# Column halves for the last expert of a set, TensorE's last set written out, and the final combine split around the last down product

**Profiler page.** The page is one execution under the profiler, slowest core; times in us unless marked ns, Lnnn a source line. Parts: engine busy times, 40 slices in busy tenths (PEclk is TensorE's granted clock), DMA queues, the critical chain, the costliest instruction groups (busy, mean ns, idle before and its releaser), DMA issues.

```text
span 1199.8 us, 30287 instructions
## 1 busy us (share of the span) xinstructions
PE 971.5 (81%) x13366; PEld 720.3 (60%) x13366; DVE 397.7 (33%) x894; ACT 257.4 (21%) x632; POOL 91.7 (8%) x92
## 2 busy tenths in 40 slices
PE   9999999999887777777776777767777777777776
PEld 7887777777665555555554555545555555555554
DVE  5866446446322222222222222222222222222223
ACT  7546554453111010101111111101010101010100
POOL 0001443441000000000000000000000000000000
PEclk9999999999998898889989899898999898998989
DMA  8222224519999999999999999999999999999996
GB/s 318 101 70 71 71 80 202 211 71 374 428 426 426 426 428 429 429 429 428 429 428 428 429 428 429 428 429 428 428 428 428 428 429 428 428 428 428 428 428 261
DMA packets 36586, 427.33 MB, mean 356 GB/s; under 512 B 4032, under 2 KB 4160, under 8 KB 11584
## 3 DMA queue, kind: packets, MB, share of 16 engines
q1 hardware_dynamic: 36400, 426.47, 84.8%
q10 hardware_dynamic: 144, 0.26, 0.1%
HBM read 424.62 MB, written 2.10 MB: 356 GB/s over the span
## 4 chain that ended last, share of the span: by engine, by line
DMA 63%; PE 32%; DVE 2%; ACT 1%; issue 1%; SPq 0%; DVEq 0%
DMA ring<-w_gate 60%; PE bank L902 8%; PE bank L594 5%; PE bank L596 4%; PE bank L595 4%; DMA ring<-w_up 2%; PE bank L716 2%; PE bank L685 1%; PE bank L698 1%; PE bank L856 1%; PE bank L939 1%; PE bank L861 1%; PE bank L763 1%; PE bank L655 1%; ACT regions L1047 1%
## 5 line engine op out<-in xcount | busy, mean ns | idle before, releaser
L902 PE MATMUL bank<-ring,regions 128*32 128x128 f32 x8128 | 295.7, 306 | 185.8 <-DMA ring<-w_gate 163.9
L902 PEld LDWEIGHTS bank<-ring,regions 128*32 128x32 f32 x8128 | 254.1, 123 | 265.5 <-DMA ring<-w_gate 142.5
L1473 DVE TENSOR_TENSOR regions<-regions,bank 128x512 f32<-128x512 f32 x136 | 93.2, 687 | 355.7 <-PE bank L861 354.0
L939 PE MATMUL bank<-ring,regions 128*32 128x256 f32 x2048 | 123.8, 382 | 29.4 <-ACT regions L1143 26.4
L861 PE MATMUL bank<-regions 128*128 (+1 forms) x256 | 140.2, 675 | 1.3 <-DVE regions L1498 1.3
L1141 ACT ACTIVATE regions<-bank 128x128 f32<-128x128 f32 x64 | 17.7, 277 | 553.0 <-PE bank L902 553.0
L856 PE MATMUL bank<-regions 128*128 (+1 forms) x1024 | 131.5, 281 | 0.1
L856 PEld LDWEIGHTS bank<-regions 128*128 128x128 f32 x1024 | 119.2, 191 | 13.1 <-issue 12.9
L939 PEld LDWEIGHTS bank<-ring,regions 128*32 128x32 f32 x2048 | 66.0, 109 | 71.0 <-ACT regions L1143 43.2
L1498 DVE COPY regions<-bank 32x256 f32<-32x256 f32 x128 | 54.3, 424 | 113.5 <-PE bank L939 112.6
L1540 POOL TENSOR_TENSOR regions<-regions 128x512 f32<-128x512 f32 x17 | 18.2, 1068 | 879.7 <-PE bank L930 878.8
(11 more groups left out here) (171 smaller groups left out, 822.7 us busy)
## 6 DMA issues: line engine op xcount, KB each, us to landing
ring<-w_down SPq DMA_DIRECT2D x63, 2048.0 KB, 27.3
ring<-w_up SPq DMA_DIRECT2D x63, 2048.0 KB, 26.8
ring<-w_gate SPq DMA_DIRECT2D x62, 2048.0 KB, 26.1
ring<-w_pairs SPq DMA_DIRECT2D x24, 512.0 KB, 4.3
ring<-w_gate SPq DMA_DIRECT2D x4, 1024.0 KB, 7.4
ring<-w_pairs SPq DMA_DIRECT2D x8, 256.0 KB, 5.5
regions<-x SPq DMA_DIRECT2D x4, 512.0 KB, 11.1
ring<-w_pairs SPq DMA_DIRECT2D x2, 1024.0 KB, 6.0
```

The lines of the kernel that those rows point to most:

```text
L902: last = mm(bank[2 + e % 2][SLOTS * j:SLOTS * (j + 1), what * P:(what + 1) * P], xT[:, 0, k, SLOTS * e:SLOTS * (e + 1)], held_at(n)[:, k * ...
L939: last = mm(bank[6][SLOTS * q:SLOTS * (q + 1), 0:256], hiddenT[:, SLOTS * j:SLOTS * (j + 1)], held_at(n_down)[:, j * D + q * 256:j * D + ( ...
L1473: return ve.tensor_tensor(part, part, bank[b][:, :], ALU.add)
```

**Timings so far.**

| what | value |
|---|---|
| time, median of 3 runs | 1201.55 us (1201.44 to 1201.59) |
| time of the profiled execution | 1201.61 us |
| its span in the trace | 1199.8 us |
| TensorE matmul busy | 971.5 us (81%) |
| VectorE busy | 397.7 us (33%) |
| ScalarE busy | 257.4 us (21%) |
| HBM, mean over the span | 356 GB/s |
| chain that ended last | DMA 63%, PE 32% |

**Reference program.**

```python
def expert_block(args):
    xb, e = args
    return (jax.nn.silu(xb @ w_gate[e]) * (xb @ w_up[e])) @ w_down[e]

ys = lax.map(expert_block, (xs, block_exp)).reshape(P, D_)
out = jnp.zeros((N + 1, D_), F32).at[row_tok].add(ys.astype(F32) * row_gate[:, None])[:N]
...
x = x + hierarchical_moe(h, ...)      # x: 512 tokens x 1024 columns, float32
```

**Change tried.** The columns of w_down are stored so that the first 512 output columns of a matrix lie ahead of the second 512. The load of a set's last down matrix is issued as two loads of 1 MB with a semaphore each. Every down product is made in two halves of 4 x 128 columns, the first in bank 6 and the second in bank 4, and each half is copied to y_rows by itself. TensorE's loop ends one set earlier, and its last set is a copy of the loop's body that leaves out the gathers (it only counts their semaphore up), transposes the gated picks ahead of the hidden rows, and in the last expert runs the four combine matmuls of the first column half between the two halves of the down product. The final adds and stores run over the first half of the columns for all token tiles, then over the second. VectorE's and ScalarE's loops keep their order otherwise. counts_i has a third column with the number of sets that TensorE loops over.

```diff
--- before.py
+++ after.py
@@ -435,7 +439,15 @@
 
         def final_bank(t, half):
 
-            return (2 * t + half + 2) % 8
+            return ((2, 3, 7, 0), (1, 5, 6, 4))[half][t]
+
+        def y_place(e, at, half, q):
+
+            return y_rows[SLOTS * e:SLOTS * (e + 1), at, half * 512 + q * P:half * 512 + (q + 1) * P]
+
+        def y_psum(half, q):
+
+            return bank[(6, 4)[half]][SLOTS * q:SLOTS * (q + 1), 0:P]
 
         def mix_bank(g, i, half):
             return half if g == 1 and i == TILES - 1 else 7
...
@@ -524,6 +536,12 @@
 
             def load_loop(n, first_expert):
 
+                if n == SET_LOADS - 1:
+                    held, matrix = ring[:, LOOP_AT[n % LOOP_RING], :], source(n, first_expert + matrix_of(n)[0])
+                    sp.dma_start(held[:, 0:PIECE // 2], matrix[:, 0:PIECE // 2]).then_inc(half_down_in, 16)
+                    sp.dma_start(held[:, PIECE // 2:PIECE], matrix[:, PIECE // 2:PIECE]
+                                 ).then_inc(loop_in[n % LOOP_RING], 16)
+                    return
                 sp.dma_start(ring[:, LOOP_AT[n % LOOP_RING], :], source(n, first_expert + matrix_of(n)[0])
                              ).then_inc(loop_in[n % LOOP_RING], 16)
 
...
@@ -573,10 +591,10 @@
                 with sp.Fori(1, rounds) as r:
                     with sp.Fori(0, EXPERTS // SET) as s:
                         load_set(s * SET, r * EXPERTS + s * SET)
-            for t in range(TILES):
-                for half in range(2):
+            for half in range(2):
+                for t in range(TILES):
                     columns = slice(half * 512, (half + 1) * 512)
-                    sp.wait_ge(added, rounds * (2 * EXPERTS) + (2 * t + half + 3))
+                    sp.wait_ge(added, rounds * (2 * EXPERTS) + (TILES * half + t + 3))
                     sp.dma_start(out[t * P:(t + 1) * P, columns], resid[:, t, columns]).then_inc(out_stored, 16)
             sp.wait_ge(out_stored, 16 * 2 * TILES)
 
...
@@ -865,9 +883,14 @@
             passes = pe.value_load(counts_i[0:1, 0:1], min_val=ITERS, max_val=ITERS * MAX_ROUNDS)
             pe.wait_ge(first_half_in, 3 * 16)
 
-            def set_pass(sets, first_turn):
-
-                this, other = sets % 2, (sets + 1) % 2
+            def final_combine(half):
+
+                for t in range(TILES):
+                    combine(t, half, 0, to=final_bank(t, half))
+
+            def set_pass(sets, first_turn, past=0, final=False):
+
+                this, other = (1, 0) if final else (sets % 2, (sets + 1) % 2)
                 first_set = first_turn and sets == 0
                 for e in range(SET):
                     done = sets * SET + e
...
@@ -913,49 +936,63 @@
                                 pe.wait_ge(added, done * 2 + (half + 1))
                                 combine(e, half, this, to=COMBINE_BANK[half])
 
-                    def gather_next():
-                        if e == 0:
-                            pe.wait_ge(pick_done, sets + 2)
-                        pe.wait_ge(xT_done, done + 3)
-                        gather(e, pick[:, other])
-
-                    if not (first_set and e == 0):
-                        gather_next()
-                    pe.wait_ge(hidden_done, done + 1)
-                    tr(bank[4][:, 0:P], hidden, ident).then_inc(hiddenT_psum, 1)
-                    if e == SET - 1:
+                    def turn_spread():
                         pe.wait_ge(pickg_done, sets + 1)
                         pe.wait_ge(added, done * 2 + 4)
                         for t in range(TILES):
                             last = tr(bank[5][:, t * P:(t + 1) * P], pick_gated[:, t, :], ident)
                         last.then_inc(spread_psum, 1)
 
-                    pe.wait_ge(hiddenT_done, done + 1)
-                    wait_landed(n_down)
+                    def gather_next():
+                        if final:
+                            pe.sem_inc(gather_psum, 1)
+                            return
+                        if e == 0:
+                            pe.wait_ge(pick_done, sets + 2)
+                        pe.wait_ge(xT_done, done + 3)
+                        gather(e, pick[:, other])
+
+                    if not (first_set and e == 0):
+                        gather_next()
+                    if e == SET - 1 and final:
+                        turn_spread()
+                    pe.wait_ge(hidden_done, done + 1)
                     pe.wait_ge(y_done_act, done + 1)
                     pe.wait_ge(y_done_dve, done + 1)
-                    for j in range(FQ):
-                        for q in range(4):
-                            last = mm(bank[6][SLOTS * q:SLOTS * (q + 1), 0:256], hiddenT[:, SLOTS * j:SLOTS * (j + 1)],
-                                      held_at(n_down)[:, j * D + q * 256:j * D + (q + 1) * 256],
-                                      start=(j == 0), stop=(j == FQ - 1))
-                    last.then_inc(down_psum, 1)
+                    tr(bank[4][:, 0:P], hidden, ident).then_inc(hiddenT_psum, 1)
+                    if e == SET - 1 and not final:
+                        turn_spread()
+                    pe.wait_ge(hiddenT_done, done + 1)
+                    for half in range(2):
+                        if e == SET - 1 and not first_turn and half == 0:
+                            pe.wait_ge(half_down_in, past * 16 + 16)
+                        else:
+                            wait_landed(n_down)
+                        for j in range(FQ):
+                            for q in range(4):
+                                at = half * (PIECE // 2) + j * 512 + q * P
+                                last = mm(y_psum(half, q), hiddenT[:, SLOTS * j:SLOTS * (j + 1)],
+                                          held_at(n_down)[:, at:at + P], start=(j == 0), stop=(j == FQ - 1))
+                        last.then_inc((down_first, down_psum)[half], 1)
+                        if final and e == SET - 1 and half == 0:
+                            pe.wait_ge(spread_done, sets + 2)
+                            pe.wait_ge(xT_done, done + 1 + SET)
+                            pe.wait_ge(y_first_act, done + 1)
+                            pe.wait_ge(y_first_dve, done + 1)
+                            final_combine(0)
                     if first_set and e == 0:
                         gather_next()
 
             for s in range(RING // SET):
                 set_pass(s, True)
-            with pe.Fori(RING // SET, passes * 2) as s:
-                set_pass(s, False)
+            loop_sets = pe.value_load(counts_i[0:1, 2:3], min_val=2 * ITERS - 1 - RING // SET,
+                                      max_val=2 * ITERS * MAX_ROUNDS - 1 - RING // SET)
+            with pe.Fori(0, loop_sets) as s:
+                set_pass(s + RING // SET, False, s)
+            set_pass(loop_sets + RING // SET, False, loop_sets, True)
             pe.wait_ge(y_done_act, passes * ITER + 1)
             pe.wait_ge(y_done_dve, passes * ITER + 1)
-            pe.wait_ge(spread_done, passes * 2 + 1)
-            pe.wait_ge(added, passes * (2 * ITER) + 2)
-            for t in range(TILES):
-                if t == TILES - 1:
-                    pe.wait_ge(xT_done, passes * ITER + SET)
-                for half in range(2):
-                    combine(t, half, 0, to=final_bank(t, half))
+            final_combine(1)
 
 
         @block.scalar
...
@@ -1145,11 +1182,11 @@
                         act.wait_ge(spread_psum, sets + 1)
                         fn(spread.rearrange("p t s -> p (t s)"), bank[5][:, :], ACT.Copy
                            ).then_inc(spread_done, 1)
-                    act.wait_ge(down_psum, done + 1)
-                    for q in range(2):
-                        last = fn(y_rows[SLOTS * e:SLOTS * (e + 1), 1 - b, q * 256:(q + 1) * 256],
-                                  bank[6][SLOTS * q:SLOTS * (q + 1), 0:256], ACT.Copy)
-                    last.then_inc(y_done_act, 1)
+                    for half in range(2):
+                        act.wait_ge((down_first, down_psum)[half], done + 1)
+                        for q in range(2):
+                            last = fn(y_place(e, 1 - b, half, q), y_psum(half, q), ACT.Copy)
+                        last.then_inc((y_first_act, y_done_act)[half], 1)
 
 
         @block.vector
...
@@ -1493,11 +1531,11 @@
                         for half in range(2):
                             chunks = slice(4 * half, 4 * half + 4)
                             ve.tensor_copy(xT[:, 0, chunks, :], xT[:, 1, chunks, :]).then_inc(xT_moved, 1)
-                    dve.wait_ge(down_psum, done + 1)
-                    for q in range(2, 4):
-                        last = ve.tensor_copy(y_rows[SLOTS * e:SLOTS * (e + 1), 1 - b, q * 256:(q + 1) * 256],
-                                              bank[6][SLOTS * q:SLOTS * (q + 1), 0:256])
-                    last.then_inc(y_done_dve, 1)
+                    for half in range(2):
```

(41 more changed lines are left out.)

**Outcome.** Slower: a run takes 2.4% more time than it did.

The changed kernel takes 1229.95 us (median of six runs, 1227.52 to 1232.0) against 1201.33 us before (six runs): a ratio of 1.0236, 95% interval 1.0225 to 1.0247. It is 28.6 us slower, and the profiled execution took 1229.13 us, its span 1227.3 us instead of 1199.8 us. The predicted 1202.6 us missed it by 27 us.

The account below looks back on a forecast made before the run. The prediction took the loop to be bound by its loads until the last up matrix lands, with only the tail counting after. It summed 1201.55 + 0.8 (tail) + 0.3 (clock) = 1202.6 us, range 1200.9 to 1204.5.

Parts of the forecast that it names:

- The step that failed: TensorE's loop: bound by its loads until the last up matrix lands, so work changed in earlier sets moves nothing.
- The tail: After the last up product: VectorE's eight final adds wait behind the second copies, end 14.8 us after it, 0.8 us later.
- its own terms: After the last up product: second copies end at 8.6 us, VectorE's loop end takes 0.5 us, eight adds 0.70 us each.
- The stores: At the end of the kernel: the stores end 2.4 us after the last add.
- The clock: Last gate product: without gathers TensorE idles more, and a slow product at low clock pushes the up product by 0.3 us.
- The way to slower: Low clock from last up product through first combines: adds 1.4 us and 2 to 3 us more, 1205.5 us; slower 0.18.

**Why the prediction was wrong.**

**The main cause.** The change splits each down product in two, which adds 64 instructions for each expert, 256 for each set, to the body of TensorE's loop. At 1749 instructions a turn the loop is fetched from memory anew in every turn (nine blocks of 16 KB); at 1493, and still at 1621, nothing is fetched after the first turn. With the fetches the turn takes 60.65 us instead of 58.73 us, and the kernel 1229.95 us instead of 1201.33 us. The last gate matrix lands 25.6 us later than before, out of 27.5 us that the span grew. The kernel before with two sets in each turn of the loop, and the same instructions otherwise, took 1219.74 us; with the split products alone 1228.67 us; with half of these splits (1621 instructions a turn) 1203.02 us; and the whole change, with the products left whole in the loop, 1206.12 us.

**The step that failed** was the first one: the loop is bound by its loads, so work changed in earlier sets moves nothing, and only the end of the program counts. This put the loop's share at nothing; the code added to the loop brought 23.8 of the 28.6 us. The loop is bound by its loads, before and after. But the prediction counted instructions only as work of an engine. The added matmuls cost TensorE no time that matters (its busy time rose by 11 us of 1227), while their code became traffic in the stream that bounds the kernel.

The Trainium skill, "Runtime: NRT & Kernel Launch", section "Instruction fetch mechanics", tells of blocks of 16 KiB (256 instructions) and of 128 KiB, 2048 instructions, for TensorE. The block size agrees with the trace: 148 blocks, 2.42 MB. The capacity is not where a loop here stops being kept: 1749 instructions were below it and were fetched anew, so the measured limit, between 1621 and 1749, decides. The same section says that prefetch is purely sequential with no cache that helps, and that a taken branch out of the present window stops the engine for a fetch. The first of these does not hold here: thirteen turns of 1621 instructions passed without a block. The second shows above the limit, where TensorE stood for 5.93 and 3.09 us behind the branch of one turn and for up to 6.4 us behind others.

**Why nine small fetches cost 1.9 us.** They take time of the 16 DMA engines, and of eight of them above all. In the packet records of the changed kernel's trace, between 500 and 1100 us, a fetched block took 1.08 us, and 224 of the 13,981 data packets of 16 KB took 1.17 us instead of 0.61; before, none did. In the three turns from 425 to 609 us never fewer than 16 packets were under way, so no engine ran dry, and yet these turns took 60.4, 60.1 and 62.5 us. In each of them the nine blocks took 9.9 us of an engine's time and eight slowed data packets 4.2 us more. Spread over 16 engines that would be 0.9 us a turn, on eight of them 1.8 us. Later turns had up to 32 slowed packets and took no longer, 60.5 us on average.

The landings say that it was eight. Each load is counted in by 16 semaphore counts, read here as one for each DMA engine. From the eighth count of a load to the ninth it took 0.4 us at 424 us and 5.9 us at 596 us: one half of the engines fell behind the other by 1.9 us a turn, as much as a turn grew. From then on it took between 5.8 and 10.2 us, and 10.0 us for the last gate matrix; in the kernel before it stayed at 1.2 or 1.3 us. TensorE needs the whole matrix, so the slower eight set the time of a turn, and at the end of the stream exactly eight had work left for some 10 us. Which engines they are is not in the trace.

TensorE's lateness adds little by comparison. Ten extra matmuls that held it up by 8.9 us at the head of each turn brought the kernel to 1202.63 us only, though this moved the first up product of a set by 4.3 us only (measured from the last down product of the set before), and in the changed kernel it moved by 8.5 us. And in the changed kernel fewer than 16 packets were under way for 20 of the 600 us between 500 and 1100 us, and for none of the first three turns, which had the full loss already.

**The tail, taken by itself, was read fairly.** The prediction let VectorE's eight final adds wait behind its copies of the second down half and end 14.8 us after the last up product, 0.8 us later than before (its own terms, 8.6, 0.5 and 8 times 0.70, make 14.7). In the changed kernel they end at 1223.71 us, 14.1 us after it, against 13.97 us: still no gain from the earlier combines, but the term was 0.6 to 0.7 us too large, since eight adds in a row take 4.87 us, 0.61 each, not 0.70.

```profile
1207.63 1.95 PE L925 MATMUL bank<-ring,regions 128*32 128x128 f32 x64
...
1218.36 0.18 DVE L1549 TENSOR_SCALAR regions<-regions 128x32 f32<-128x32 f32 x1
...
1218.84 4.87 DVE L1511 TENSOR_TENSOR regions<-regions,bank 128x512 f32<-128x512 f32 x8 [0.30 <-DVE regions L1549]
```

**The stores** were taken to end 2.4 us behind the last add, as before. They ended 3.6 us behind it: the adds now come every 0.61 us instead of every 0.86, and a store of 256 KB takes 2.9 us from issue to landing instead of 2.0 (medians). This is 1.2 us that the prediction had not counted.

**The clock** step, 0.3 us for a slow last gate product, held in kind: with the gathers gone, that product ran at a low granted clock and took 3.10 us. The up product began 5.45 us after it instead of 4.90, but these 0.55 us are not the clock's alone, as its matrix had landed only at 1207.59 us, 0.04 us before it began. The change with whole products in the loop gives the clock's part: there the matrix landed at 1183.91 us and the product, behind a gate product of 3.33 us, began at 1184.20 us, 0.3 us later, as forecast.

```profile
1203.00:1207.00 4.00, 4.00 (x47) 2.69 (x40) 0.14 (x1) 0.00 (x0) 0.00 (x0) 0.60 0.48 205
```

That stretch, the gate product's second half and the combines behind it, was granted 0.60 of the full 2.4 GHz, so most of it ran at the lower level, 1.2 GHz. TensorE had stood still for 2.8 us before that gate product. The way to slower that the prediction priced, the low clock holding through the up product and the first combines, did not happen: from 1207 to 1215 us the granted clock was 1.00.

**The sum by parts.** Without the refetch, that is with whole products in the loop, the change cost 4.8 us (3.1 to 6.5 by the interval): 2.5 us by the later landing of the last gate matrix (1.0 us of it built up over the loop, 1.5 us with the blocks of the written-out last set), 0.3 us by the clock, 0.15 us by the adds and 1.2 us by the stores make the 4.1 us that its span grew. The other 23.8 us went with the refetch. So the prediction missed a second and smaller term as well: everything but the refetch comes to about 1206 us, and not 1202.6.

**What to carry to other kernels.**

Count the instructions of a loop's body before adding to it. A matmul in float32 is four instructions in these records (two weight loads and two matmuls), so splitting a product in two for the sake of a tail doubles its code in every turn, while its busy time hardly moves (1.93 us for a down product before, 1.95 us for its two halves) and shows nothing. The signs in a profile are idle time of an engine put down to "issue" right behind its branch, and a q8 line that grew; in this kernel, which lives on its DMA bandwidth, the refetch was paid there and not at the engine. A special last pass is better written out by itself, with the loop's own body left as short as it was; here even that was 4.8 us slower than no change, 1.5 us of it with the blocks that the written-out code had to fetch.

**What the runs showed of the hardware that was not expected.**

- TensorE's loop ran 1621 instructions a turn without one fetch after its first turn, and fetched nine blocks of 16 KB in each turn at 1749; at 2971 it fetched 13 or 14. By the 256 instructions of a block that the Trainium skill gives ("Runtime: NRT & Kernel Launch", section "Instruction fetch mechanics"), a turn is an estimated 6.8 and 11.6 blocks long, so each fetches about two more than its own length.
- A block of 16 KB took 1.08 us beside the loads, where a data packet of 16 KB takes 0.61 us, and for each block two or three data packets on average took 1.17 us.
- The time of the fetches fell on one half of the 16 DMA engines: in three turns that half fell 5.5 us behind the other, while no engine was idle.
- Behind a branch to code that has to be fetched, TensorE stood for up to 6.4 us under a full stream of loads.
